# Hybrid decoder layer: score products as pairs of heads over 64 rows each, and the attention stages in a new order

**Profile.** One profiled execution on the slowest core, in us unless ns is written; L12 is line 12 of the kernel. 1 busy time (PEld: TensorE's weight loads), 2 busy tenths in 40 slices (PEclk: granted clock), 3 DMA queues, 4 the chain that ended last, 5 costly groups with the idle time before them and its releaser, 6 DMA issues.

```text
span 217.2 us, 3326 instructions; the slowest of 8 cores (215.7 to 217.2 us)
## 1 busy us (share of the span) xinstructions
PE 196.1 (90%) x1122; PEld 167.7 (77%) x1122; DVE 155.8 (72%) x341; ACT 134.6 (62%) x279; POOL 116.2 (53%) x135
## 2 busy tenths in 40 slices
PE   0399999999999999989999999999999879899980
PEld 0299999999898879758788887879998568688750
DVE  4379999584589999999899990756545675945452
ACT  3579999176592977345456146958677777934232
POOL 2224440539737899999989759410433203982011
PEclk9999999999999999999999999999999979999997
DMA  4998896713711274594734710000252200550002
GB/s 94 231 338 237 219 322 217 201 57 93 198 50 48 78 195 119 131 330 137 192 104 141 200 49 2 0 3 0 91 155 67 78 0 0 160 133 3 0 2 97
DMA packets 13681, 25.91 MB, mean 119 GB/s; under 512 B 2272, under 2 KB 3424, under 8 KB 13664
## 3 DMA queue, kind: packets, MB, share of 16 engines
q1 hardware_dynamic: 13664, 25.70, 41.9%
HBM read 25.17 MB, written 0.52 MB: 118 GB/s over the span
## 4 chain that ended last, share of the span: by engine, by line
PE 36%; DVE 6%; POOL 5%; issue 4%; ACT 3%; POOLq 0%; DVEq 0%
PE psum L844 7%; PE psum L849 7%; PE psum L850 6%; PE psum L851 6%; PE psum L1043 5%; POOL wlo L431 5%; PE psum L1009 2%; DVE sm L1403 2%; DVE zb L1485 1%; ACT whi L554 1%; PE psum L1124 1%; DVE plo L1184 1%; PE psum L1023 1%; PE psum L1022 1%; ACT yhi L564 1%
## 5 line engine op out<-in xcount | busy, mean ns | idle before, releaser
L431 POOL TENSOR_TENSOR wlo<-wraw,whi 128x512 fp32r<-128x512 f32 x56 | 71.0, 1300 | 43.2 <-ACT whi L554 41.4
L849 PE MATMUL psum<-whi,uhi 128*128 128x512 f32 (+1 forms) x128 | 50.8, 397 | 1.5 <-POOL wlo L431 1.4
L851 PE MATMUL psum<-whi,ulo 128*128 128x512 f32 (+1 forms) x128 | 49.0, 383 | 0.0
L850 PE MATMUL psum<-wlo,uhi 128*128 128x512 f32 (+1 forms) x128 | 49.0, 383 | 0.0
L554 ACT ACTIVATE whi<-wraw 128x512 fp32r<-128x512 f32 (+1 forms) x62 | 36.5, 625 | 9.9 <-DMA wraw<-wrest 9.7
L1342 DVE TENSOR_SCALAR_CACHE_REDUCE hits<-score,cand 128x1024 uint8<-128x1024 f32 x31 | 39.6, 1279 | 1.0
L849 PEld LDWEIGHTS psum<-whi,uhi 128*128 128x128 f32 x128 | 24.2, 189 | 7.9 <-POOL wlo L431 4.3
L851 PEld LDWEIGHTS psum<-whi,ulo 128*128 128x128 f32 x128 | 24.2, 189 | 4.0
L850 PEld LDWEIGHTS psum<-wlo,uhi 128*128 128x128 f32 x128 | 24.3, 190 | 3.3
L473 POOL TENSOR_TENSOR flo<-fraw,fhi 128x516 fp32r<-128x516 f32 x8 | 10.5, 1311 | 20.4 <-ACT fhi L591 20.4
L1184 DVE TENSOR_TENSOR plo<-psum,phi 128x512 fp32r<-128x512 f32 x16 | 10.9, 690 | 10.1 <-PE psum L851 5.7
(11 more groups left out here) (227 smaller groups left out, 435.7 us busy)
## 6 DMA issues: line engine op xcount, KB each, us to landing
wraw<-wrest SPq DMA_DIRECT2D x56, 256.0 KB, 3.6
xraw<-xt SPq DMA_DIRECT2D x7, 512.0 KB, 7.3
fraw<-wfirst SPq DMA_DIRECT2D x8, 258.0 KB, 5.9
wraw<-wkeys SPq DMA_DIRECT2D x6, 224.0 KB, 8.0
xraw<-xt SPq DMA_DIRECT2D x2, 256.0 KB, 5.1
caus<-caus SPq DMA_DIRECT2D x1, 512.0 KB, 5.9
h<-xrows SPq DMA_DIRECT2D x1, 512.0 KB, 6.8
fgain<-fgain SPq DMA_DIRECT2D x1, 512.0 KB, 7.0
```

What stands on the lines that cost most here:

```text
L431: g.tensor_tensor(split_of(c, 1)[:, k, 0:CHUNK_W[c]], raw, hi, ALU.subtract).then_inc(s_wlo, 1)
L849: te.matmul(dst, xh, wh, start=first, stop=False, **kw)
L850: te.matmul(dst, xh, wl, start=False, stop=False, **kw)
L851: return te.matmul(dst, xl, wh, start=False, stop=last, **kw)
```

**Old kernel.**

| what | value |
|---|---|
| time before, median of 3 | 218.71 us |
| the profiled execution | 219.02 us, span 217.2 us on the slowest core |
| busy in the span | TensorE 196.1, VectorE 155.8, ScalarE 134.6, GpSimd 116.2 us |
| TensorE busy, stretch 143 to 174 us | 29.47 of 31 us, granted clock 1.00 |
| TensorE busy, stretch 174 to 189 us | 13.62 of 15 us, granted clock 0.89 |
| TensorE busy, stretch 189 to 217 us | 20.95 of 28 us, granted clock 0.95 |
| index scores on TensorE | 54.12 to 61.6 us, between units of the projection |
| VectorE waits for the first A scores | 4.90 us, ending at 135.78 us |
| TensorE's wait before the first A transposes | 0.43 us, for the split of B's queries |
| first transposes of B's weights | 170.09 us |

**Computes.**

```python
def reference(x, ...):                      # x (1, 1024, 1024), one layer
    u = rmsnorm(x, norm_in_gain)
    qa, ka, va, za, qb, ckv, zb, iq, ik, iw = split_columns(u @ w_in)
    # A: 8 heads of 64, three dilated windows, merged by their softmax denominators
    o_a = dilated_mixture(rope(qa), rope(ka), va)
    y_a = rmsnorm(o_a * silu(za), branch_norm_gain_a)
    # B: 4 index heads of 64 score each key, the best 256 are kept
    ckv = rmsnorm(ckv, kv_norm_gain)
    kb = rope(ckv @ w_uk)                   # one key for all 8 B heads
    score = sum_h iw[h] * relu(rope(iq)[h] . rope(rmsnorm(ik)))   # causal
    sel = top_k(score, 256)
    p = softmax(rope(qb) . kb[sel] / 8)     # 8 heads
    o_b = (p @ ckv[sel]) @ w_uv             # latent of 128, then 64 a head
    y_b = rmsnorm(o_b * silu(zb), branch_norm_gain_b)
    h = x + concat(y_a, y_b) @ w_out
    return rmsnorm(h, final_norm_gain)
```

**Modification.**

- Index and B queries are no longer stacked. Two heads are turned by one 128-column transpose, one head in each half of the rows, with a high and a low copy. A pair of heads takes three products each on 64 rows; B's pairs use the same function as A's.
- Scores of B: the pairs of heads 8 to 11 stand among A's transposes and values, the pairs 12, 13 and 14, 15 among the transposes of B's first group (before, only heads 14 and 15 were there, late among the B scores). The masks and exponentials follow.
- The third and fourth step for ties come before the first two masks; the rotation of B's queries on GpSimd comes after two of the four key splits; the second gates of A come after the first split of B's weights.
- The gates of A take one operation for each head, with the reciprocal sum and the gate; the gates of B too, and the two scalings of zb by the reciprocal sums are gone.
- The buffers of transposed A weights lie apart from those of the B weights, and a wait for the A values goes.

```diff
-SCORES_J = {0: 14, 1: 15}
+MASK_J = {0: 12, 1: 13, 2: 14, 3: 15}
+PAIR_J = {0: 6, 2: 7}
...
-        pt = at("pt", [P, 2, NKA], F32, U + 32 * K)
+        pt = [at("pt0", [P, NKA], F32, W0), at("pt1", [P, NKA], F32, W0 + 12 * K)]
...
-            rope_query("QB", 2)
-
             for p in range(HA // 2):
                 for n, cols in enumerate((slice(0, 512), slice(512, NKA))):
...
+                if p == 1:
+                    rope_query("QB", 2)
...
             def pb_high(gr, j):
                 n = T * gr + j
-                if n == 0:
-                    act.wait_ge(s_pv, HA)
...
-                if j - 1 in SCORES_J:
-                    exps(SCORES_J[j - 1])
+                if j - 1 in MASK_J:
+                    exps(MASK_J[j - 1])
...
-                te.matmul(dst, q, ikhi[:, cols], start=True, stop=False)
-                te.matmul(dst, q, iklo[:, cols], start=False, stop=True).then_inc(s_isc, 1)
+                for n, (q, k) in enumerate(((iqhi, ikhi), (iqhi, iklo), (iqlo, ikhi))):
+                    for e in range(2):
+                        ins = te.matmul(idx_bank(4 * p + 2 * half + e), q[lanes[e], p, :], k[lanes[e], cols],
+                                        start=n == 0, stop=n == 2)
+                        if n == 2:
+                            ins.then_inc(s_isc, 1)
...
-            unit("K", 2, {1: idx_keys, 5: lambda: [idx_scores(n) for n in range(4)]})
-            unit("K", 3, {1: lambda: [idx_scores(n) for n in range(4, 6)],
-                          3: lambda: [idx_scores(n) for n in range(6, 2 * IH)]})
+            unit("K", 2, {1: idx_keys, 5: lambda: [idx_pair(0, half) for half in range(2)]})
+            unit("K", 3, {1: lambda: idx_pair(1, 0), 3: lambda: idx_pair(1, 1)})
...
-                pe.wait_ge(s_keylow, 2 * (p + 1))
-                lanes = (slice(0, HD), slice(HD, P))
-                for cols in (slice(0, 512), slice(512, NKA)):
-                    for n, (q, k) in enumerate(((qahi, khi), (qahi, klo), (qalo, khi))):
+                if p < HA // 2:
+                    pe.wait_ge(s_keylow, 2 * (p + 1))
+                    last = NKA
+                    parts = [(q[:, p, :], k[:, p, :]) for q, k in ((qahi, khi), (qahi, klo), (qalo, khi))]
+                else:
+                    pe.wait_ge(s_fv, freed(USE_AT[("qb",)])[1])
+                    last = SEQ
+                    parts = [(q[:, p - HA // 2, :], k[:, :]) for q, k in ((qbhi, kbhi), (qbhi, kblo), (qblo, kbhi))]
+                for cols in (slice(0, 512), slice(512, last)):
+                    for n, (q, k) in enumerate(parts):
                         for e in range(2):
...
-            def scores(i):
-                pe.wait_ge(s_mk, i - 1)
...
-                    te.matmul(dst[:, cols], qbst[:, head, :], kbhi[:, cols], start=True, stop=False)
-                    ins = te.matmul(dst[:, cols], qbst[:, head, :], kblo[:, cols], start=False, stop=True)
-                ins.then_inc(s_sc, 1)
...
             p_turn(3)
+            pair_scores(3)
             values(2)
-            pair_scores(3)
             p_turn(4)
+            pair_scores(4)
             values(3)
             p_turn(5)
             values(4)
-            scores(8)
             p_turn(6)
+            pair_scores(5)
             values(5)
-            scores(9)
             p_turn(7)
             values(6)
-            scores(10)
             values(7)
-            scores(11)
-            scores(12)
-            scores(13)
...
             for j in range(T):
                 pb_turn(0, j)
-                if j in SCORES_J:
-                    scores(SCORES_J[j])
+                if j in PAIR_J:
+                    pair_scores(PAIR_J[j])
...
-                src = psum[:, B_VALUES[gr], :].rearrange("p (h c) -> p h c", c=P)[:, :, 0:HD]
-                step(v.tensor_tensor(oa[:, cols].rearrange("p (h d) -> p h d", d=HD), src,
-                                     rden[:, heads].unsqueeze(2).to_broadcast([P, GH, HD]), ALU.mult))
-                v.tensor_tensor(oa[:, cols], oa[:, cols], za[:, cols], ALU.mult).then_inc(s_on, 1)
...
+                for head in range(GH * gr, GH * (gr + 1)):
+                    d = slice(head * HD, (head + 1) * HD)
+                    ins = v.scalar_tensor_tensor(oa[:, d], values_a(head)[:, 0:HD], rden[:, head:head + 1], za[:, d],
+                                                 ALU.mult, ALU.mult)
+                ins.then_inc(s_on, 1)
...
+            mask(7)
             p_copy(4)
-            mask(7)
+            mask(8)
+            p_copy(5)
             normalise_a(0)
-            p_copy(5)
-            mask(8)
+            mask(9)
             p_copy(6)
-            mask(9)
+            mask(10)
             p_copy(7)
-            mask(10)
             mask(11)
-            mask(12)
-            normalise_a(1)
-            mask(13)
...
-                step(v.tensor_tensor(zb[:, cols].rearrange("p (h d) -> p h d", d=HD),
-                                     zb[:, cols].rearrange("p (h d) -> p h d", d=HD),
-                                     rden[:, heads].unsqueeze(2).to_broadcast([P, GH, HD]), ALU.mult))
+            def invert_b():
+                dve.wait_ge(s_ex, HEADS)
+                step(v.reciprocal(rden[:, HA:HEADS], denom[:, HA:HEADS]))
...
-                v.tensor_tensor(ob[:, cols].rearrange("p (h d) -> p h d", d=HD), src,
-                                zb[:, cols].rearrange("p (h d) -> p h d", d=HD), ALU.mult).then_inc(s_ob, 1)
+                for n in range(GH):
+                    head = GH * gr + n
+                    d = slice(head * HD, (head + 1) * HD)
+                    ins = v.scalar_tensor_tensor(ob[:, d], psum[:, B_UV[gr], n * P:n * P + HD],
+                                                 rden[:, HA + head:HA + head + 1], zb[:, d], ALU.mult, ALU.mult)
+                ins.then_inc(s_ob, 1)
...
             for j in range(T):
                 pb_low(0, j)
                 if j == YA_J:
                     y_low(("ya",), 0, 4)
-                if j in SCORES_J:
-                    mask(SCORES_J[j])
-            normalise_b(0)
-            normalise_b(1)
+                if j == 0:
+                    normalise_a(1)
+                if j in MASK_J:
+                    mask(MASK_J[j])
+            invert_b()
             y_mean(0)
```

More of the change, by code:

```diff
@@ L103 @@
 USES += [(("K", p, n), "A") for p in range(HA // 2) for n in range(2)]
-USES += [(("qb", 0), "V"), (("qb", 1), "V")]
+USES += [(("qb",), "V")]
 for _h in range(HA):
@@ L236, in hybrid_layer @@
         iklo = at("iklo", [P, SEQ], F32R, UT + 4 * K)
-        iqst = at("iqst", [P, IH * P], F32R, UT + 8 * K)
+        iqhi = at("iqhi", [P, IH // 2, P], F32R, UT + 8 * K)
+        iqlo = at("iqlo", [P, IH // 2, P], F32R, UT + 9 * K)
         ikdup = at("ikdup", [P, T, 2, HD], F32, UT + 10 * K)
@@ L255, in hybrid_layer @@
         va = at("va", [P, TA, WIDTH + HD], F32, G + 12 * K)
-        qbst = at("qbst", [P, HB, P], F32R, G)
+        qbhi = at("qbhi", [P, HB // 2, P], F32R, G)
+        qblo = at("qblo", [P, HB // 2, P], F32R, G + 2 * K)
         oa = at("oa", [P, WIDTH], F32, G + 4 * K)
@@ L344, in score_banks, with idx_place, idx_bank @@
             return psum[:, 2 * (i % 2):2 * (i % 2) + 2, :].rearrange("p a b -> p (a b)")
+        def idx_place(n):
+            p, half, e = n // 4, n // 2 % 2, n % 2
+            return 2 * p + e, half
+        def idx_bank(n):
+            return psum[:, 2 * (n % 2) + n // 2 % 2, :]
         def values_a(head):
@@ L551, in w_high @@
                 elif k == 0 and c == C_OUT1:
-                    act.wait_ge(s_sc, HA)
+                    act.wait_ge(s_pv, HA)
                     act.wait_ge(s_tr, USE_AT[("P", HA - 1, 1)] + 1)
@@ L635, in relu_step @@
                 act.wait_ge(s_isc, n + 1)
-                src = psum[:, 2 * (n // 2 % 2) + n % 2, :]
+                src = idx_bank(n)
                 a.activation(src, src, ACT.Relu).then_inc(s_rel, 1)
@@ L641, in _ @@
             highs(C_ZA, 1, 4)
-            part_high(("iq",), (iqst[0:HD, :], tbank(("iq",), slice(0, HD))))
+            part_high(("iq",), (iqhi[:, :, :].rearrange("p n q -> p (n q)"), tbank(("iq",))[:, 0:IH * HD]))
             evac("K", 1)
@@ L722, in _ @@
             key_high(3)
-            for n in range(2):
-                part_high(("qb", n), (qbst[0:HD, 4 * n:4 * n + 4, :].rearrange("p h q -> p (h q)"),
-                                      tbank(("qb", n), slice(0, HD))))
+            part_high(("qb",), (qbhi[:, :, :].rearrange("p n q -> p (n q)"), tbank(("qb",))))
             evac("V", 5)
@@ L730, in p_copy @@
                     act.wait_ge(s_pv, head - 1)
-                bank_copy(("P", head, 0), pt[:, head % 2, 0:512], tbank(("P", head, 0)))
+                bank_copy(("P", head, 0), pt[head % 2][:, 0:512], tbank(("P", head, 0)))
             out0 = STREAM.index(C_OUT0) * STEPS
@@ L743, in _ @@
             w_high(out0 + 1)
+            exps(6)
             p_copy(4)
-            exps(6)
```

(87 more changed lines are left out.)

**Outcome.** Change in run time: +0.34%.

The changed kernel took 219.43 us (median of 18 runs), the kernel before 219.01 us beside it (18 runs); the ratio is 1.0034, with a 95% interval of 1.0017 to 1.0050. So the change made the kernel 0.3% slower. The forecast was 215.6 us, with a range of 213.4 to 218.2 us.

What follows compares the result with a forecast made beforehand. The prediction took TensorE to bound the stages touched. Its terms, 1.8 + 0.8 + 0.7 + 1.0 + 1.0 - 1.7 - 0.5, made 3.1 us less: 215.6 us, range 213.4 to 218.2 us.

Steps and rivals of the forecast that it cites:

- Slots saved in B's scores: B's score products: 64-row products in pairs take 24 slots instead of 32, 1.8 us less.
- Slots saved in the index scores: Index score products: 12 slots instead of 16, 0.9 us less, of which 0.8 us was counted.
- Query turns and splits: Query transposes halve; one split replaces two, removing the 0.43 us wait ahead of A's first transposes: 0.7 us less.
- The wait of the last pair: Among B's weight transposes, TensorE waits about 3 us instead of 1.38 us, which gives back 1.7 us.
- Earlier splits: Two more masks are out of the way of the later splits, which come earlier: 1.0 us less.
- Gates of B: Both zb scalings and TensorE's 0.98 us wait go, 1.0 us less; four short gate operations add about 0.5 us.
- The strongest way to the other side: Last pair waits over 5 us, lowered clock stretches the B stage: 4 to 5 us given back, ending at 220 us.

Runs made afterwards that it cites:

- the one with the masks first: The changed kernel with A's second gates and the second split of B's weights after head 13's mask on VectorE: 217.53 us, ratio 0.9894.

**Why the prediction was wrong.**

The forecast was 215.6 us, 3.1 us less; the changed kernel took 219.43 us beside 219.01 us before it. The main cause: B's scores in pairs hold four score banks until both heads are masked, and the last pair, put among the transposes of B's weights behind two masks, a split and A's gates, left TensorE idle for 2.68 us, after which the granted clock fell on five of eight cores. In each of the 18 runs the slowest core was one with a lowered mean clock. With B's scores stacked again (eight slots more) and all else as changed, the kernel took 217.72 us at a ratio of 0.9929 to the kernel before, 1.05% below the changed kernel's 1.0034. With only VectorE's order changed, so that the wait is 1.44 us, it took 217.53 us (0.9894); with only the last pair one turn later it took 217.92 us (0.9925).

- **Slots saved in B's scores (32 slots to 24, forecast: 1.8 us less). This step failed.** The slots are saved, and each keeps its pitch of 0.23 us, but the time isn't. In the kernel with VectorE's order changed, stacking the heads again went from a ratio of 0.9894 to 0.9855. Between these two, at full clock, the pairs took 0.7 us off TensorE's busy time and added 2.1 us of idle time. The busy time saved is small because the products around a pair get longer: one pair of B in place of two stacked heads took 0.34 us less for itself and 0.28 us more for the transposes ahead and the value products behind. The idle time comes from the banks: a pair starts only when two masks are done where a stacked head needs one, and the masks of a pair begin only behind its last slots. The Trainium skill, "TensorEngine Tiling (Array Packing)", section "Key Properties", says that changing the tiling mode drains TensorE; the longer borders in the trace agree. Its section "Gotcha 1: PSUM Pressure" says that different row tiles write to different PSUM banks; so it is here, where the two heads of a pair run side by side, each into its own two of the four score banks.
- **Slots saved in the index scores (forecast: 0.8 us less). This step failed too.** The stretch from the first index product to the transposes of A's keys got 0.4 us longer (72.23 to 72.63 us), and with the index scores alone stacked again it was 72.24 us. The three blocks are short (six, three and three slots), so that the borders outweigh the slots: a block of three takes 1.50 us where four stacked slots took 1.33 us, and the block of six 2.20 us where eight took 2.26 us.
- **Query turns and splits (0.7 us less): right** in kind and nearly in size. The stretch from A's first to its second pair went from 9.92 to 9.37 us. The wait for the split of B's queries, which was to go, only shrank from 0.43 to 0.28 us.
- **The wait of the last pair (about 3 us, 1.7 us given back; 3 less the 1.38 us of before is 1.6): right in the wait, wrong in its price. This step failed too.** The wait was 2.68 us. I had put down a lowered clock as in the kernel before and gave it no term in the sum; there it hit one core and lengthened the stage by 0.3 us. Now it hit five, and on them the stage from B's first transposes to the first product with the value weights took 22.64 to 22.90 us instead of 21.35 us, 1.3 to 1.5 us more. As the slowest core counts, this was paid in all 18 runs, as far as the mean clock of the cores shows. In the kernel before the stage took 20.77 us, so on these cores it is 1.9 to 2.1 us longer, and the 1.7 us that the stages ahead of it had gained went here.
- **Earlier splits (1.0 us less): this step failed as well.** The value products wait in TensorE's order behind the last pair: the first began at 176.26 us instead of 175.06 us, and no split ahead of it could help. Further on in the stage a new wait of 0.95 us for a split stands, ending at 184.93 us. ScalarE rounds those weights at 183.48 us, behind the exponential of head 15 (181.82 us; before, 177.44 us). The masks had moved later on VectorE, and their exponentials with them. This is read from the trace: the wait is there in all six experiments, and none moved that exponential alone.
- **Gates of B (1.0 us less ahead, 0.5 us more at the end): right.** With the old gates back in the changed kernel, the stage ahead was 1.2 us longer, the end 0.44 us shorter, and the time 220.72 us (ratio 1.0064, against 1.0034).

Together, on a core that keeps the clock, the stages give 0.4 us more for the index, 0.55 us less for the turns, 1.35 us less for A's values, 0.6 us more for B's first group, 0.45 us more at the end and 0.24 us less between the transposes of A's keys and its first pair: 0.7 us less, where 3.1 us were forecast. On a core that loses it, 1.3 to 1.5 us come on top, 0.6 to 0.8 us more than before. The measured change, 0.4 us by the medians (219.43 against 219.01 us) and 0.7 us by the ratio, fits the cores that lose it. The gates of A, the steps for ties and the rotation of B's queries were not run alone, nor was a kernel with both the index and B's scores stacked. The strongest way to the other side that I named, a wait that then costs clock, is what happened, at half the wait that I had asked for.

**What to carry to other kernels.**

Count a TensorE saving in slots only where nothing holds the products: ask how many PSUM banks a new grouping takes at once, and which masks or copies must end before the next group can start. Halved rows gave little here: a block of three slots between 128-row products lost 0.17 us, and a block of six saved 0.06 us. When masks move, follow what stands behind them on ScalarE too. Before a wait is put on TensorE between two dense stages, look for ready work to put ahead of it (one line in the order was worth 1.1% here), because beyond the wait itself a lowered clock can follow, on a part of the cores, and the slowest core sets the time.

**What was unexpected of the hardware.**

- **The clock behind a wait.** With a wait of 2.68 us ahead of the last pair, the clock fell from 2.4 to 1.2 GHz (slots from 0.23 to 0.43 us apart) on 16 of 24 cores in the profiled runs of three kernels: the changed one, the one with the index scores stacked and the one with the old gates. With that wait at 1.44 us or less, in four kernels, it fell on none of 32. Over all their runs, a mean clock as low as on those sixteen cores (0.988 or less) is seen on 3 of 200 cores of these four kernels, on 76 of 144 of the changed kernel and on 31 of 240 of the kernel before. The kernel before had waits of 1.38 and 0.42 us close together and, in its profiled run, one core of eight with a lowered clock. Between the changed kernel and the one with the masks first, TensorE's work and order are the same and the length of this wait differs; why one core falls and its neighbour with the same instructions doesn't, the traces don't show.
- **A border between row shapes.** Going from 128-row to 64-row products lengthened two distances by about 0.1 us each (0.30 and 0.34 us instead of 0.20 and 0.23), and going back two more (0.32 and 0.31 us instead of 0.23 and 0.20), without any wait in the profile. A change of shape on 128 rows can show such a distance too: behind the 128-column value products the first stacked score product stands 0.31 us ahead of the next (158.22 to 158.53 us in the kernel before).
- **A small loss didn't heal.** The three index blocks took 0.27 us longer on core 0 (2.20, 1.50 and 1.49 us against 2.26, 1.33 and 1.33 us), and more than 60 us later, at the transposes of A's keys, the difference was 0.4 us, though TensorE has waits for GpSimd's splits in that stretch, which might have taken it up. They sum up to 1.7 us there, against 1.4 us before.
